# Which engine makes the low parts of four MLP weights

### What does this kernel compute?

```python
def _sq_relu_mlp(h, w_up, w_down):
    a = jax.nn.relu(h @ w_up)
    return (a * a) @ w_down

def reference(x, mem, ...):
    m = _rmsnorm(mem, g_mem)
    x = x + _hybrid_mixer(_rmsnorm(x, g_mix), w_in, b_forget, w_out)
    x = x + _cross_attention(_rmsnorm(x, g_xattn), m, w_xq, w_xk, w_xv, w_xo)
    x = x + _sq_relu_mlp(_rmsnorm(x, g_mlp), w_up, w_down)
    return _rmsnorm(x, g_final)
```

### What does the change do?

The units `U_MLP + 2`, `+ 6`, `+ 10` and `+ 14` get their low parts from GpSimd instead of VectorE. The first two belong to the second block of `up`, the third to the third block of `up`, the fourth to the first block of `down`. All waits on low parts go through `lo_ready`, which follows `low_by_pool`. Nothing else changes.

```diff
 U_MORE = UNIT["down", 0]
+MLP_BY_POOL = (U_MLP + 2, U_MLP + 6, U_MLP + 10, U_MLP + 14)
...
 def low_by_pool(n):
 
-    return U_K - 1 <= n < U_XK and n != U_K + 2
+    return U_K - 1 <= n < U_XK and n != U_K + 2 or n in MLP_BY_POOL
```

### What did one profiled run look like?

One profiled execution on the slowest core, in us unless ns is written; L12 is line 12 of the kernel. 1 busy time (PEld: TensorE's weight loads), 2 busy tenths in 40 slices (PEclk: granted clock), 3 DMA queues, 4 the chain that ended last, 5 costly groups with the idle time before them and its releaser, 6 DMA issues.

```text
span 408.7 us, 5726 instructions; the slowest of 8 cores (407.4 to 408.7 us)
## 1 busy us (share of the span) xinstructions
PE 399.4 (98%) x2080; PEld 342.6 (84%) x2080; DVE 298.1 (73%) x461; ACT 287.4 (70%) x434; POOL 23.7 (6%) x19
## 2 busy tenths in 40 slices
PE   9999999999999999999999999999999999999994
PEld 8888788888878888999999998788887778888883
DVE  3535633357767777989999969884468899988594
ACT  3645768367478676889986664885456999988572
POOL 1000000005400220221000000000000000000000
PEclk9999999999999999999999999999999999999998
DMA  6999747842284202265249999999997999999601
GB/s 151 268 190 255 230 127 225 243 101 65 50 214 92 51 6 54 46 169 152 54 118 265 275 299 279 325 273 278 314 328 232 309 329 316 306 338 322 237 4 51
DMA packets 57946, 81.15 MB, mean 199 GB/s; under 512 B 6272, under 2 KB 31184, under 8 KB 57776
## 3 DMA queue, kind: packets, MB, share of 16 engines
q1 hardware_dynamic: 57792, 80.73, 67.7%
q0 software_dynamic: 128, 0.07, 0.1%
HBM read 80.19 MB, written 0.89 MB: 198 GB/s over the span
## 4 chain that ended last, share of the span: by engine, by line
PE 87%; DVE 5%; ACT 5%; issue 2%; ACTq 0%; POOL 0%; DVEq 0%; POOLq 0%
PE psG L753 16%; PE psO L1012 9%; PE psG L648 5%; PE psG L649 5%; PE psG L650 5%; ACT w_hi L1060 3%; PE psO L788 3%; PE psS L776 3%; PE psG L997 2%; PE psG L998 2%; PE psG L996 2%; PE psO L844 2%; PE psO L846 2%; PE psO L845 2%; DVE w_lo L1323 2%
## 5 line engine op out<-in xcount | busy, mean ns | idle before, releaser
L1323 DVE TENSOR_TENSOR w_lo<-raw,w_hi 128x1024 fp32r<-128x1024 f32 (+1 forms) x119 | 138.6, 1210 | 34.0 <-ACT w_hi L1060 33.8
L1060 ACT ACTIVATE w_hi<-raw 128x1024 fp32r<-128x1024 f32 (+1 forms) x126 | 126.9, 1048 | 27.5 <-DMA raw<-in_w_in 18.7
L753 PE MATMUL psG<-hT_hi,w_hi 128*128 128x512 f32 (+1 forms) x128 | 46.7, 365 | 0.0
L753 PE MATMUL psG<-hT_hi,w_lo 128*128 128x512 f32 (+1 forms) x128 | 45.7, 357 | 0.0
L753 PE MATMUL psG<-hT_lo,w_hi 128*128 128x512 f32 (+1 forms) x128 | 45.6, 356 | 0.0
L1299 POOL TENSOR_TENSOR w_lo<-raw,w_hi 128x1024 fp32r<-128x1024 f32 x8 | 20.1, 2518 | 163.0 <-ACT w_hi L1060 163.0
L1165 ACT ACTIVATE k_hh<-k_scaled 64x512 fp32r<-64x512 f32 (+1 forms) x32 | 18.1, 565 | 14.9 <-DVE k_scaled L1445 14.7
L753 PEld LDWEIGHTS psG<-hT_hi,w_lo 128*128 128x128 f32 x128 | 24.0, 188 | 2.6
L753 PEld LDWEIGHTS psG<-hT_lo,w_hi 128*128 128x128 f32 x128 | 24.1, 188 | 2.2
L753 PEld LDWEIGHTS psG<-hT_hi,w_hi 128*128 128x128 f32 x128 | 24.1, 188 | 2.2
L996 PE MATMUL psG<-w_hi,aT_hi 128*128 128x512 f32 x64 | 25.3, 396 | 0.3 <-ACT a_sq L1260 0.3
(11 more groups left out here) (247 smaller groups left out, 909.4 us busy)
## 6 DMA issues: line engine op xcount, KB each, us to landing
raw<-in_w_up SPq DMA_DIRECT2D x32, 512.0 KB, 16.0
raw<-in_w_down SPq DMA_DIRECT2D x32, 512.0 KB, 16.3
raw<-in_w_in SPq DMA_DIRECT2D x23, 512.0 KB, 6.4
xT<-in_xT SPq DMA_DIRECT2D x16, 256.0 KB, 8.2
x_nat<-in_x SPq DMA_DIRECT2D x8, 512.0 KB, 6.6
raw<-in_w_out SPq DMA_DIRECT2D x8, 512.0 KB, 12.6
raw<-in_w_xv SPq DMA_DIRECT2D x8, 512.0 KB, 13.1
raw<-in_w_xq SPq DMA_DIRECT2D x8, 512.0 KB, 16.8
```

Of the source, the lines that this page charges most:

```text
L753: mm = nc.tensor.matmul(dst, w[:, tile(k)], h[:, k, tok], start=(r == 0), stop=(r == 3 * KT - 1))
L1060: nc.scalar.activation(dst, src, ACT.Copy, scale=scale).then_inc(done, 1)
L1323: nc.vector.tensor_tensor(dst, src, hi.bitcast(f32), ALU.subtract).then_inc(done, 1)
```

### How fast was the old version?

| what | before |
|---|---|
| time, median of 3 (lowest to highest) | 411.8 us (410.63 to 411.81) |
| the profiled execution's own time | 410.68 us |
| its span on the slowest core | 408.7 us |
| granted TensorE clock, mean, by core | 0.995 to 0.999 |
| TensorE busy | 399.4 us (98%) |
| VectorE busy | 298.1 us (73%) |
| ScalarE busy | 287.4 us (70%) |
| GpSimd busy | 23.7 us (6%) |
| low part on VectorE (L1323), 119 of them | mean 1210 ns |
| high part on ScalarE (L1060), 126 of them | mean 1048 ns |
| low part on GpSimd (L1299), 8 of them | mean 2518 ns |

### What was predicted before the run?

TensorE was taken to bound the kernel; waits for GpSimd's second and third low parts, less ScalarE's gaps and a 0.15 us lead, summed to 0 to 0.2 us: 411.9 us, between 410.7 and 412.9.

### Faster or slower?

Slower: a run takes 0.6% more time than it did.

The changed kernel takes 414.01 us (median of 15 runs) against 411.28 us (median of 15 runs) before. The ratio is 1.006, with a 95% interval of 1.005 to 1.0069: it is slower by about 2.5 us, 0.6% of the time before.

A forecast was written before the change was run, and what follows sets the result against it.

The forecast's parts named there:

- What VectorE gains lies off the path: Before the MLP: VectorE waits for ScalarE's high parts anyway; the residual add and ScalarE come forward 0.15 us at most.
- the gaps: TensorE's idle 0.34 us before 321.66 and 0.49 us before 329.73, set by ScalarE, forecast to take back delay.
- What counts is whether GpSimd delivers in time.: At the moved weights in the MLP: TensorE waits about 0.55 us for the second and is 0.66 us late at the third.
- the forecast's sum: TensorE's delay at the moved weights: 0.55 less 0.34, then about 0.66 less 0.49 us, leaving about 0.17 us.
- The first and the last of the four have over a microsecond to spare.: First and fourth moved weights: GpSimd's low parts are ready over a microsecond before TensorE needs them.
- The way to a slower kernel: GpSimd takes 2.86 us per low part; both TensorE waits grow 0.45 us, end 0.6 us later; chance of slower 0.16.

### Why was the prediction wrong?

The main cause: while a subtraction on GpSimd reads SBUF, VectorE's subtraction with both inputs in SBUF stands still until it ends. With the four low parts moved to GpSimd, VectorE's next low parts took 2.59 and 2.67 us instead of 1.22, each ending 1.08 us after GpSimd's. With the first of the four alone on GpSimd, which TensorE never waits for, the cores' spans were 1.05 us longer. With all four back on VectorE and GpSimd reading other data that nobody waits for, they were 3.35 us longer; with GpSimd only writing for the same time, 0.05 us shorter.

- The forecast had it that "What VectorE gains lies off the path" and that the residual add ahead of the MLP comes at most 0.15 us earlier. This is the step that failed. It took it for granted that the two engines subtract side by side. VectorE gained nothing: its low part of the weight after the first moved one was held until GpSimd had finished, and the residual add behind it started 1.21 us later instead. ScalarE's conversions and relus follow from that add, so the engine that sets the gaps moved too, and the gaps no longer served to take back a delay of ScalarE's own.
- "What counts is whether GpSimd delivers in time." The reading of GpSimd's own times, 2.42 us each, was right: it took 2.40 to 2.49 us for the first three. TensorE waited 0.60 us for the second weight (0.55 forecast) and 0.16 us for the third (0.45 by the forecast's sum, which is 0.66 less the 0.21 us by which TensorE would have been late already). With these two alone moved, the spans grew by 0.25 us, near the 0 to 0.2 us that the forecast put on the whole change. But this was the small part of it.
- "The first and the last of the four have over a microsecond to spare." TensorE waited for neither, and that was beside the point: these two cost the most, 1.05 us for the first alone, and 1.0 us for the fourth (2.5 us with all four, 1.5 us with the first three). They cost it through the VectorE low parts next to them.
- The way to a slower kernel that the forecast did name was GpSimd taking 2.86 us for each subtraction with VectorE busy, and 412.4 us. It had the right pair of engines but the wrong victim. It looked at what VectorE does to GpSimd; what the same stretch of the trace of before shows of VectorE went into no term:

```profile
94.77 0.68 DVE L1399 TENSOR_TENSOR gate_z<-gate_e,rstd_row 8x512 f32<-8x512 f32 x1
95.49 2.77 DVE L1402 TENSOR_SCALAR gate_z<-gate_z,b_col 8x1024 f32<-8x1024 f32 x1
```

This is VectorE's timeline of the kernel before, beside the two GpSimd subtractions that ran from 94.81 to 100.53 us. An operation on 8x1024 elements takes 2.77 us there, while a 128x1024 subtraction takes 1.22 and another 8x1024 one 1.21. In the changed kernel's trace the same operation starts at 95.67 us, is all but done when GpSimd's pair starts at 96.38, and takes 0.74 us. So this one was held too, though it reads only one large operand from SBUF, with a column of eight numbers beside it. The stretch was a warning that the two engines block each other, and the 2.86 us that GpSimd's two took on average beside it the other half of it. It does not give the price for a subtraction of two SBUF inputs, as the row at 94.77, started just ahead of GpSimd, took its usual 0.68 us.

The Trainium skill, "SBUF — State Buffer", section "Who interferes with whom", says: "A DVE instruction with two SBUF inputs contends with a GpSimd instruction that reads SBUF, not with one that only writes it". The runs agree on both halves: 2.59 us instead of 1.22 beside a subtraction on GpSimd, and an unchanged 2.36 us for two beside memsets. The Trainium skill says on the same page, in the section "SBUF: two separate sides", that whichever of the two starts first gets the shared ports for its whole instruction and the other fully blocks. The ends 1.08 us after GpSimd's fit this, and so does a case the other way round: with VectorE making all four and GpSimd subtracting other data, VectorE started 0.11 us ahead once and GpSimd's took 2.87 us instead of 1.98.

### What carries over to other kernels?

Moving part of a series of subtractions from VectorE to GpSimd did not give two engines' worth of work here, where both inputs lie in SBUF. VectorE's next low part came about 0.9 us into each 2.4 us subtraction on GpSimd and became 1.4 to 1.6 us longer by standing still for what was left of it. So the 1.2 us saved on each cost more than that again, and at a moment that suited GpSimd, not the critical chain. Before moving work between two engines, look in the trace for a place where both already ran at once and read the durations on both sides, not only of the one that is to take the work. And judge a weight's slack not only by who waits for it, but by what stands behind the instruction that it may hold up: here a residual add queued behind a held low part cost more than a weight that came late.

### What did the runs show of the hardware beyond that?

- The hold is seen in the length of an instruction, not as idle time: VectorE's total for low parts rose from 138.6 to 139.9 us though it made four fewer.
- A VectorE subtraction with one input from PSUM is not held: 0.68 us in the middle of GpSimd's fourth subtraction.
- A VectorE operation with a single large input in SBUF can be held as well: 2.77 us beside GpSimd's subtractions, 0.74 us where it ran ahead of them.
- GpSimd's time differs with the instruction: 2.40 us for the difference of two tiles written as fp32r, 1.98 us for that of one tile with itself written as float32, and 0.98 us for a memset (half of 1.97 us for two), all of 128x1024. The two subtractions differ in operands and in output type, and no run tells which of them makes the 0.42 us.
